# Two of four x loads requested later in the opening stage of a transformer layer

**Profiler page.** How to read it: one execution, slowest core, us unless ns; L and a number is a source line. 1 busy time by engine, 2 the same in 40 slices (tenths; PEclk the granted TensorE clock), 3 DMA queues, 4 the chain that set the end, 5 groups by cost and what they waited for, 6 DMA issues and landing times. The chain is left out here.

```text
span 3056.0 us, 43871 instructions
## 1 busy us (share of the span) xinstructions
PE 2734.4 (89%) x14368; PEld 2158.6 (71%) x14370; DVE 1630.6 (53%) x3084; ACT 1031.6 (34%) x1888; POOL 424.5 (14%) x367
## 2 busy tenths in 40 slices
PE   6899999995998899999997799589999999999960
PEld 2677788884777778988987688466676667677730
DVE  2622334422887877666674455666553664531507
ACT  4411211111666655444444343122222222222224
POOL 0111111100000000000000000023342333332310
PEclk8899999997999999999998899689999999999985
DMA  6122245535332233232202444358867787864648
GB/s 226 58 94 89 90 138 177 193 113 158 97 98 76 78 89 88 73 84 89 81 11 63 145 141 147 118 219 309 327 208 285 292 302 258 326 213 162 210 178 362
DMA packets 129647, 494.06 MB, mean 162 GB/s; under 512 B 16820, under 2 KB 41476, under 8 KB 115920
## 3 DMA queue, kind: packets, MB, share of 16 engines
q1 hardware_dynamic: 101912, 386.56, 37.2%
q0 software_dynamic: 25680, 98.79, 9.2%
q10 hardware_dynamic: 1896, 6.70, 0.6%
HBM read 391.76 MB, written 100.24 MB: 161 GB/s over the span
## 5 line engine op out<-in xcount | busy, mean ns | idle before, releaser
L1754 PE MATMUL ex_yp<-ex_w_down_raw,ex_hidT 128*128 128x512 f32 x752 | 338.1, 593 | 1.3 <-ACT ex_hidT L1809 1.3
L437 PE MATMUL prj_acc<-h_hi,prj_w_hi 128*128 128x512 f32 x800 | 331.2, 414 | 7.8 <-DVE prj_w_lo L654 7.6
L437 PE MATMUL prj_acc<-h_hi,prj_w_lo 128*128 128x512 f32 x800 | 313.5, 392 | 0.0
L1849 DVE CAST ex_w_gate_hi<-ex_w_gate_raw 128x2048 fp32r<-128x2048 f32 x64 | 80.9, 1264 | 435.6 <-PE ex_gp L1725 336.2
L437 PE MATMUL prj_acc<-h_lo,prj_w_hi 128*128 128x512 f32 x800 | 313.0, 391 | 0.0
L978 PEld LDWEIGHTS fox_value<-unit_v,fox_probT 128*128 128x128 f32 x2176 | 271.1, 192 | 17.2 <-ACT fox_probT L1008 6.8
L978 PE MATMUL fox_value<-unit_v,fox_probT 128*128 128x64 f32 x2176 | 276.3, 271 | 3.8 <-ACT fox_probT L1008 3.3
L1754 PEld LDWEIGHTS ex_yp<-ex_w_down_raw,ex_hidT 128*128 128x128 f32 x752 | 139.2, 190 | 141.1 <-issue 136.7
L998 ACT ACTIVATE fox_prob<-fox_prob,fox_low 128x128 f32<-128x128 f32 (+15 forms) x128 | 153.6, 1200 | 114.5 <-DVE fox_low L1043 114.0
L944 PE MATMUL diff_score<-unit_k_both,unit_q_hi 128*128 128x512 f32 (+2 forms) x320 | 146.5, 458 | 42.8 <-DMA unit_v<-v_d 34.1
L437 PEld LDWEIGHTS prj_acc<-h_hi,prj_w_hi 128*128 128x128 f32 x800 | 151.0, 189 | 45.7 <-issue 8.3
(11 more groups left out here) (290 smaller groups left out, 5549.0 us busy)
## 6 DMA issues: line engine op xcount, KB each, us to landing
ex_w_gate_raw<-in_w_gate SPq DMA_DIRECT2D x32, 2048.0 KB, 9.4
ex_w_up_raw<-in_w_up SPq DMA_DIRECT2D x32, 2048.0 KB, 11.0
ex_w_down_raw<-in_w_down SPq DMA_DIRECT2D x32, 2048.0 KB, 10.1
w_raw<-in_w_in POOLq DMA_DIRECT2D x24, 512.0 KB, 4.7
unit_q_hi<-q_hi_d SPq DMA_DIRECT2D x32, 384.0 KB, 5.1
unit_q_lo<-q_lo_d SPq DMA_DIRECT2D x32, 384.0 KB, 5.2
mod_xs<-in_w_ada SPq DMA_DIRECT2D x8, 1024.0 KB, 6.5
q_hi_d<-prj_hi SPq DMA_DIRECT2D x32, 256.0 KB, 2.2
```

The costliest lines, as they stand in the source:

```text
L437: mm = pe.matmul(bank, a_[:, k, :], b_[:, k, rhs_cols], start=(k == 0 and a_ is w_hi[w] and b_ is h_hi), stop=(k == KT - 1 and a_ is w_lo[w]))
L1754: mm = pe.matmul(yp[half][:, :], hidT[:, k, :], t.raw["w_down"][:, at], start=(k == 0), stop=(k == FT - 1))
L1849: dve.tensor_copy(w_hi[name][:, at], t.raw[name][:, at]).then_inc(s_hi[name], 1)
```

**Old kernel.**

| what | value |
| --- | --- |
| median time, 3 runs | 3060.95 us |
| profiled execution: its time, its span | 3057.92 us, 3056.0 us |
| TensorE matmul busy, whole span | 2734.4 us (89%) |
| mean granted TensorE clock, whole span | 0.947 |
| a piece of `w_ada`, 1 MB, issue to landing, min/median/max of 8 | 5.0/6.5/18.8 us |
| a group of x, 2 MB, issue to landing, min/median/max of 4 | 8.3/15.1/24.2 us |
| first product of `project` (forget gate) starts | 106.28 us |

**Computes.**

```python
mod = (jax.nn.silu(c) @ w_ada[l] + b_ada[l])[:, None, :]
sh_a, sc_a, gt_a, sh_f, sc_f, gt_f = jnp.split(mod, 6, axis=-1)

h = rms_norm(x, g_pre_attn[l]) * (1.0 + sc_a) + sh_a
proj = h @ w_in[l]
```

**Change tried.** The second and third group of x are no longer requested together with the first. ScalarE's queue requests the second when the first two products are done, ahead of squaring the first group, and the third when four are done, ahead of squaring the second. Each of the first three groups is normalised one piece later.

```diff
-        NORMAL_AT = (3, 5, 6)
+        NORMAL_AT = (4, 6, 7)
...
-                for g in range(EARLY):
-                    load_x(act, g)
+                load_x(act, 0)
                 act.wait_ge(s_lam, 2)
                 act.activation(lamexp[:, :], lamsum[:, :], ACT.Exp).then_inc(s_lamexp, 1)
                 act.wait_ge(s_const, 1)
                 for tg in range(EARLY):
+                    if tg + 1 < EARLY:
+
+                        act.wait_ge(s_mod, 2 * tg + 2)
+                        load_x(act, tg + 1)
                     square(tg)
```

**Effect.** About level: a run takes 0.2% more time than it did.

| | before | after |
| --- | --- | --- |
| median of 20 runs | 3057.97 us | 3063.48 us (3060.73 to 3072.44) |
| ratio to before, 95% interval | | 1.002 (1.0013 to 1.0027) |
| profiled execution: its time, its span | 3057.92, 3056.0 us | 3068.26, 3066.6 us |
| last row copy of the pieces starts | 60.34 us | 66.66 us |
| first fill starts | 62.33 us | 70.51 us |

The kernel became about 5.5 us slower, 0.2%: inside the 0.3% of "no change", but clear of the scatter.

The account below looks back on a forecast made before the run. The prediction took the first 62 of 3056 us to be bound by transfers. Eighth product -1.3 us and late normalising +2.5 us made about +1 us, or 0.04%: predicted 3062 us, range 3054 to 3069.

Parts of the forecast that it names:

- only the time of the gain counts: After ScalarE's first fill (62.33 us), fills and splits are unchanged, so only when the eighth piece's gain is ready matters.
- waits for nearly every piece: In the first 62 of 3056 us, TensorE was said to wait for nearly every piece of modulation weights.
- the early pieces come sooner: Opening: with one x group there, piece 2 follows piece 1 at 17.6, third done near 27, not 38.5; some 12 us won.
- the gain is given back at pieces 4 and 6: Moved groups beside pieces 4 and 6: landing near 31 and 47 us, slow products behind pauses; eighth product likeliest 59 us.
- nearly all of the 12 us: Of some 12 us won early, nearly all goes back by the eighth product, at 58 to 62 us against 60.3.
- the late normalising delays the gain: Normalising the third group (0.15 + 2.74 us) stands behind the last copy (60.34), ahead of the gain: some 2.5 us delay.
- The other side: Moved groups slow the pieces little, TensorE stays fast: eighth product at 54; 3 us less the late normalising leave 3057 us.

**Why the prediction's range held and its sum did not.**

The prediction said no change, 3062 us (+1 us, 3054 to 3069). Measured was 3063.48 us, inside the range, but 5.5 us over before, with the interval clear of 1 (1.0013 to 1.0027). That 3062 and 3063.48 lie so close is in part luck: the forecast added +1 us to the median of 3 runs before, 3060.95 us, and the median of 20 runs before is 3057.97 us. The change itself was put at +1 us and measured at +5.5.

**Main cause.** The second and third group of x, 2 MB each, now travel beside the fourth and sixth piece of modulation weights, which TensorE needs at once, and that is where the loss comes from. A piece alone took about 5 us, beside a group 10.5. TensorE pauses 5.97 and 5.98 us for them, and from the first product to the last row copy (VectorE's copy of the eighth product out of PSUM) the pieces take 54.48 instead of 48.97 us. With the requests alone moved the kernel took 3064.22 us, 6.1 us over before (ratio 1.0012 to 1.0031); with the moved groups cut to a quarter of their bytes the pauses fell to 2.58 and 2.46 us, and the same stretch to 43.60 us.

**Step: only the time of the gain counts.** The prediction held that behind the gain all runs as before. It did: from the first fill (ScalarE's first scaling of h, which needs the gain) to the first product of `project` it is 43.95 us in both kernels. Its "waits for nearly every piece" was too wide: before, TensorE waited for five of the eight, for two of these under 0.6 us.

**Step: the early pieces come sooner.** The prediction had the second product follow the first at 17.6 us and the third done near 27 instead of 38.5. The mechanism held: it was done at 27.84. But the second started at 20.16, after a pause of 2.43 us, and the first was late (12.18). The one group of x left there does not explain the whole pause: from 16 to 18 us the DMA engines were busy for 0.19 of the time, at 71 GB/s, with the second piece still on its way. What held it is open.

**Step: the gain is given back at pieces 4 and 6.** This was seen, down to the half-rate products: about 3.6 us unpaused, 6.41 and 6.44 behind the pauses. It was sized too small, and this is the step that failed, at two places. First the landing: piece 4 was put at 31 us and piece 6 at 47; they came at 34.3 and 51.3. With the third product done near 27, the second would end near 23, so the fourth piece, beside a group, was given some 8 us from its request. It takes 10.5 us: 3 MB at 327 to 332 GB/s are over 9 us already, and the piece, in packets of 1 KB, moved 0.24 MB from 28 to 31 us, while x, in packets of 4 KB, moved 0.98 MB. Second the way from the sixth piece to the end: from 47 to 59 us the prediction left 12 us, as long as before (47.91 to 60.30 us, with the sixth product at 3.62 us). After a pause it took 15.3 us (51.34 to 66.62), the sixth product alone 6.44: the slow product had been foreseen, but the likeliest value has no room for it. So piece 6 came 4.3 us late, and 3.3 us more were lost behind it. Not "nearly all of the 12 us" went back: the third product was 10.65 us ahead of the kernel before, and at the end of the pieces nothing was left of that and 6.3 us were lost besides. The eighth product, put at 59 (58 to 62), ended near 66.6 in the profiled execution; 0.8 us of that is the late first product.

**The part of the clock.** Three products ran slow before (6.20, 6.18, 5.78 us) and three after (5.55, 6.41, 6.44), so the number of slow products is not what differs between the two kernels. The clock is what makes a long pause dear. With idle matmuls filling the two pauses of the changed kernel both products took 3.61 us at a granted clock of 1.00, the way from first product to last row copy 49.52 instead of 54.48 us, and the kernel 3060.6 us (ratio to before 0.9999 to 1.0017), though the two pieces still came 11.1 and 10.6 us behind their requests. So slow transfer and slow product are one chain: taking away either most of the bytes or the slow clock removes the loss of this stretch, or nearly. The Trainium skill (TensorE: Matmul & The Clock Gate, What's actually happening) has the half rate as the state at rest, which activity lifts; the trace agrees: 0.56 granted in the product behind a pause of 5.97 us, 1.00 where the engine had been kept busy. The first product of the kernel, which is slow as well, has rows with a granted clock of 1.00, so its 5.55 us are not explained by this.

**Step: the late normalising delays the gain.** Put at 2.5 us, measured at 1.86: from last copy to first fill 3.85 us instead of 1.99, both in the changed kernel and with the normalisings alone moved (3060.65 us, 2.6 over before, ratio 0.9998 to 1.0016). The normalising itself is 0.15 + 2.74 us. Before, VectorE waited 0.9 us at this place for TensorE's last row turns; the normalising now fills that wait, which leaves about 2 us.

**The other side.** The rival course had the pieces hardly slowed and the eighth product at 54 us. That did not happen: only with a quarter of the bytes in the moved groups did the last row copy come at 54.46 us. Its sum is also off by its own terms: 60.3 less 54 is 6.3 us, not 3, and 6.3 less 2.5 leaves the 3057 us that it states.

**What stays open.** The profiled execution is 8.2 us later at the first fill, and 10.6 us at the end, against 5.5 us in the medians. Two things scatter. The start of the first product lay anywhere from 10.32 to 12.18 us in the six kernels that were profiled (11.37 before), the changed kernel having the latest. And from the first product of `project` to the end, where no code differs, the profiled executions took 2949.7 (before), 2952.1 (after), 2953.9 (requests alone), 2950.1 (normalisings alone) and 2952.8 us (pauses filled). Why that part varies by 4 us was not tried. So the two parts, some 5.5 and 1.9 us in the traces, 7.4 together, are not to be set against the 5.5 us of the medians more closely than to 2 us or so; nor do the medians of the two parts alone, 6.1 and 2.6 us, add up to it. Why the second piece came late with the DMA engines nearly idle is open too.

**What to carry to other kernels.**

Moving a large load out of a crowded stretch need not win anything; here it moved the crowd to the next small transfers that TensorE waited for. Where transfers are requested by products and products wait for transfers, a better place for a large load may be where the chain has a piece in hand (not tried here). Count the bytes of the piece and of the load together, at the rate of both, as the piece's time to landing. A long pause on TensorE is to be priced with the product behind it (6 us and 2.8 us here), and work that is moved one step later in a loop is to be looked up at the last step, where no wait hides it.

**What the runs showed of the hardware that was not expected.**

- Two DMA queues with packets of 4 KB and 1 KB moved 239 and 238 packets in the same 3 us, so 0.98 and 0.24 MB: the transfer with short rows got a fifth of the bytes.
- In the opening the counts are not even: 300 packets of x against 55 of the piece with three groups of x requested at once (the kernel before, 15 to 18 us), but also 168 against 44 with only one (the kernel after, 14 to 16 us). So the number of groups requested does not explain it. The cause was not looked for.
- In the kernel after the DMA engines were busy for only 0.19 of the time from 16 to 18 us, with the second piece, which TensorE waited for until 20.16, still under way.
- How slow a product is behind a pause did not follow from the pause alone: 6.41 us behind 5.97, 5.30 behind 2.58, but 3.61 behind 2.43 and 3.62 behind 2.46.
- 24 idle products (48 matmuls in the trace) in two stretches in which TensorE had nothing to do, took 5.0 us off the way from first product to last row copy: 49.52 instead of 54.48 us.
